# Forgetting attention: the blocks of queries 0 and 1, then 2 and 3, of a pair of heads scored in one go

**Profiler page.** One profiled execution on the slowest core, in us unless ns is written; L12 is line 12 of the kernel. 1 busy time (PEld: TensorE's weight loads), 2 busy tenths in 40 slices (PEclk: granted clock), 3 DMA queues, 4 the chain that ended last, 5 costly groups with the idle time before them and its releaser, 6 DMA issues.

```text
span 1618.5 us, 23394 instructions
## 1 busy us (share of the span) xinstructions
PE 1585.6 (98%) x8332; PEld 1256.6 (78%) x8332; DVE 900.6 (56%) x1463; ACT 722.2 (45%) x1131; POOL 714.2 (44%) x406
## 2 busy tenths in 40 slices
PE   8899999999999999999999999999999999999998
PEld 7556688888888887666788888888887777888776
DVE  7787545554541123556466676621176864687765
ACT  6433544444432224544355555533335653445542
POOL 4433244344444444544344444444444543335531
PEclk9999999999999999999999999999999999999999
DMA  7211132332333332255322333233331553224541
GB/s 255 72 53 53 53 110 87 103 104 91 91 112 109 100 106 69 86 137 140 95 92 86 96 104 100 85 127 96 123 112 48 163 148 124 98 80 114 158 144 52
DMA packets 57580, 168.87 MB, mean 104 GB/s; under 512 B 10272, under 2 KB 10400, under 8 KB 57504
## 3 DMA queue, kind: packets, MB, share of 16 engines
q1 hardware_dynamic: 55968, 163.53, 33.1%
q10 hardware_dynamic: 1536, 4.33, 0.9%
HBM read 141.08 MB, written 2.10 MB: 88 GB/s over the span
## 4 chain that ended last, share of the span: by engine, by line
PE 79%; DVE 10%; issue 4%; SPq 3%; ACT 3%; POOL 1%; DMA 0%; DVEq 0%; ACTq 0%; POOLq 0%
PE banks L1977 22%; PE banks L1979 22%; PE banks L1978 22%; PE banks L2023 2%; PE banks L2024 2%; PE banks L2025 2%; SPq L666 2%; PE banks L2254 1%; PE banks L2582 1%; SPq L642 1%; PE banks L2169 1%; DVE roped L1767 1%; DVE chain L1560 1%; DVE qk L1768 1%; ACT prob_c L843 1%
## 5 line engine op out<-in xcount | busy, mean ns | idle before, releaser
L690 POOL TENSOR_TENSOR w_lo<-raw,w_hi 128x1024 fp32r<-128x1024 f32 x252 | 610.9, 2433 | 687.5 <-ACT w_hi L776 687.2
L1977 PE MATMUL banks<-xs_hi,w_hi 128*128 128x512 f32 (+2 forms) x1488 | 589.8, 396 | 5.1 <-DVE xs_lo L1622 1.6
L1979 PE MATMUL banks<-xs_hi,w_lo 128*128 128x512 f32 (+2 forms) x1488 | 576.4, 387 | 0.0
L1978 PE MATMUL banks<-xs_lo,w_hi 128*128 128x512 f32 (+2 forms) x1488 | 575.8, 387 | 0.0
L776 ACT ACTIVATE w_hi<-raw 128x1024 fp32r<-128x1024 f32 x255 | 263.7, 1052 | 234.9 <-PE banks L1979 196.5
L1977 PEld LDWEIGHTS banks<-xs_hi,w_hi 128*128 128x128 f32 x1488 | 279.5, 188 | 79.4 <-issue 22.8
L1979 PEld LDWEIGHTS banks<-xs_hi,w_lo 128*128 128x128 f32 x1488 | 279.4, 188 | 57.7
L1978 PEld LDWEIGHTS banks<-xs_lo,w_hi 128*128 128x128 f32 x1488 | 279.9, 188 | 52.4 <-issue 0.5
L1977 PE MATMUL banks<-hid_hi,w_hi 128*128 128x512 f32 x352 | 136.9, 389 | 0.0
L1979 PE MATMUL banks<-hid_hi,w_lo 128*128 128x512 f32 x352 | 136.9, 389 | 0.0
L1978 PE MATMUL banks<-hid_lo,w_hi 128*128 128x512 f32 x352 | 136.9, 389 | 0.0
(11 more groups left out here) (276 smaller groups left out, 1966.3 us busy)
## 6 DMA issues: line engine op xcount, KB each, us to landing
raw<-wstream SPq DMA_DIRECT2D x255, 512.0 KB, 3.6
swap_c<-prob_c SPq DMA_DIRECT2D x256, 64.0 KB, 2.0
swap_f<-prob_f SPq DMA_DIRECT2D x88, 80.0 KB, 2.1
x<-xT SPq DMA_DIRECT2D x4, 512.0 KB, 9.6
out<-pt SPq DMA_DIRECT2D x8, 256.0 KB, 2.1
memx<-memT SPq DMA_DIRECT2D x4, 256.0 KB, 5.0
ws_sb<-wsT ACTq DMA_DIRECT2D x2, 512.0 KB, 4.2
rope_sb<-rope ACTq DMA_DIRECT2D x2, 512.0 KB, 6.3
```

Of the source, the lines that this page charges most:

```text
L690: nc.gpsimd.tensor_tensor(w_lo[s][:].rearrange("p k c -> p (k c)"), raw[s][:], w_hi[s][:].rearrange("p k c -> p (k c)").bitcast(f32), SUB) ...
L1977: MM(dst, w_hi[slot][:, k, :], hi, start=start, stop=False)
L1978: MM(dst, w_hi[slot][:, k, :], lo, start=False, stop=False)
L1979: return MM(dst, w_lo[slot][:, k, :], hi, start=False, stop=stop)
```

**Starting point.**

| what | value |
|---|---|
| time, median of 3 (lowest, highest) | 1619.95 us (1619.63, 1620.65) |
| span of the profiled execution | 1618.5 us |
| TensorE (PE) busy | 1585.6 us, 98% |
| VectorE (DVE), ScalarE (ACT), GpSimd (POOL) busy | 56%, 45%, 44% |
| PE busy, 661 to 775 us, where the forgetting attention lies | all but 0.65 us up to 776 us |
| granted TensorE clock there | 1.00 |
| consecutive products there, start to start | 0.23 us |
| DVE mask; maxima of b0, b1, b2, b3 | 0.43; 0.42, 0.69, 0.96, 1.23 us |
| ACT one exponential of b0, b1, b2, b3, and the read of its sum | 0.36, 0.47, 0.58, 0.68 us, and 0.20 us |
| DVE a unit out of its bank; an output of a pair out of its bank | 0.68; 0.67 us |
| PE `fox_output` of one pair, start to the next instruction | 2.4 us |

**Reference program.**

```python
def forgetting_attention(q, k, v, cum_logf):
    ...
    for i in range(s // BLOCK_Q):
        q0 = i * BLOCK_Q
        kend = q0 + BLOCK_Q
        ...
        logits = jnp.einsum("bqhd,bkhd->bhqk", qb, kb).astype(jnp.float32) * scale
        logits = logits + cum_logf[:, :, q0:kend, None] - cum_logf[:, :, None, :kend]
        ...
        p = jax.nn.softmax(logits, axis=-1).astype(vb.dtype)
        outs.append(jnp.einsum("bhqk,bkhd->bqhd", p, vb))
```

**Patch.** Two lines change. The four blocks of a pair stood 0, 3, 6 and 10 triples behind the pair's start; they stand 0, 0, 7 and 7 behind it. The pairs' starts stay: (11,0), (12,5), (14,2), (16,0), (17,5), (19,2). VectorE's program takes a unit out of its bank early, between a block's maxima and inverses, where a block stands at triple 6 or 7; with two blocks there it now does so at the first of them alone.

```diff
-B_AT += [divmod(11 * KT + 40 * p // 3 + q, KT) for p in range(MT) for q in (0, 3, 6, 10)]
+B_AT += [divmod(11 * KT + 40 * p // 3 + q, KT) for p in range(MT) for q in (0, 0, 7, 7)]
...
-                        if j in FOX_UNITS and k >= KT - 2:
+                        if j in FOX_UNITS and i == (b_steps(j, KT - 2) + b_steps(j, KT - 1) + [None])[0]:
                             unit_down(j)
```

**Effect.** The edit hardly moved the run time (+0.19%).

The changed kernel takes 1622.73 us, the median of 11 executions (1620.75 to 1624.97), against 1620.01 us for the kernel before (11 executions, 1619.63 to 1620.95). The ratio is 1.0019, with a 95% interval of 1.0010 to 1.0028: a small loss, clear of zero. The profiled execution has a span of 1620.9 us, 2.4 us over that of before.

A forecast was written before the change was run, and what follows sets the result against it. TensorE was taken to bound the stretch at full clock. Waits of 5.2 us less gains of 2.1 and 0.6 us gave net +2.5 us; the forecast was 1622.6 us, between 1619.8 and 1625.4 us.

The forecast's parts named there:

- The bound: From 655 to 785 us: TensorE idles 0.65 us in 115 us at full clock, so its gains or waits move the end.
- the first pair's b1: First pair: b1 waits 1.9 us for ScalarE's copy of the memory transposes, which ends at 664.89.
- The waits: TensorE's new waits in the first, second, fifth and sixth pairs, where blocks are wanted before other engines are through: 5.2 us.
- the second's: Second pair: b1 needs the exponentials of b3, delayed by unit 11 and a memory output: 0.4 us.
- the values at (18,3): Fifth pair: TensorE wants unit 17 for `fox_values` after 5.6 us of scores and triples, and waits 2.5 us.
- the sixth's b0: Sixth pair: b0 waits 0.4 us for keys of unit 18, behind b3's exponentials and a pair's output.
- The chain forecast for the fifth pair: Fifth pair on VectorE: unit 17 is out 7.6 us after b0's start, 8.1 with the lag left by b3.
- The gain: Fewer breaks in TensorE's stream of products: 2.1 us, and perhaps 0.6 us of idle time at the stretch's end.
- twelve breaks: Of 24 breaks in TensorE's stream of products 12 go, at 0.21 us a break.
- two new ones: Two breaks come, as `fox_values` at units 16 and 18 loses a neighbour; with these the gain is 2.1 us.
- 0.6 us of idle time at the end: End of the stretch: perhaps 0.6 us of TensorE's idle time goes too.
- The strongest way to the other side: Slack swallows fifth and sixth pairs' waits, a merge saves 0.35 us: 2.3 us against 4 us, 1618.2 us; no chance given.

**Why the prediction was right.**

**The main cause.** The changed kernel is 2.7 us slower because TensorE, which bounds this stretch, now waits twice where it didn't: 2.24 us at (18,3) for VectorE to take unit 17 out of its bank, and 1.72 us behind the first pair's b0 for ScalarE to copy the memory attention's transposes; with the first of them its clock also fell to half, which cost 1.46 us in the profiled execution. With VectorE taking unit 17 out ahead of b1, and the first pair's two blocks apart again, the same kernel took 1617.42 us, 5.3 us less than the change and 2.7 us less than the kernel before. Each wait was also made alone in the kernel before: the first took it to 1623.36 us, the second to 1622.82 us.

**The bound.** That TensorE sets the end here, and that its waits and gains pass to the end one for one, held: over seven kernels, the change and six variants with single blocks or one take-out moved, the stretch of one profiled execution from the first pair's first score to the last pair's output moved by -2.8 to +2.9 us, and the median followed it within 0.4 us in five of them and within 1.4 us in the two others (the change with unit 17 taken out early, and the kernel before with the first pair's b1 moved up).

**The waits.** Predicted were 1.9, 0.4, 2.5 and 0.4 us, 5.2 in all. Late starts in the trace were 1.95 us (the first pair's b1), 0.29 us (the second's), 2.35 us (the values at (18,3)) and 0.37 us (the sixth's b0, by its wait for the keys of unit 18), and besides 0.39 and 0.17 us where b1 of the third and fifth pairs waited for exponentials: 5.5 us. The sixth's b0 started 0.18 us late in the kernel before already (740.20 to 740.71, where other blocks start 0.33 us behind a product), so 5.4 us of this is new. The chain forecast for the fifth pair, 8.1 us from b0's start to the end of the take-out, measured 732.34 - 724.48 = 7.9 us.

**The gain was sized too small.** The prediction counted 0.21 us for each of twelve breaks, 2.1 us after two new ones, and 0.6 us of idle time at the end. It left out that a block's scores cost less behind scores than behind products: b0 and b1 together took 1.09 us, alone 0.49 and 0.75; b2 and b3 with nothing between them took 687.99 - 685.88 = 2.11 us, alone 1.02 and 1.30. So a merge of b0 and b1 gives 0.36 us and one of b2 and b3 in the second pair 0.42; where an output stands between b2 and b3, or the memory attention's transposes between the first pair's b0 and b1, it is 0.21. By these rows the twelve merges give 5 x 0.36 + 0.42 + 6 x 0.21 = 3.5 us.

The new breaks cost less than the 0.21 us each of the prediction at (16,3), where `fox_values` now stands alone between products:

```profile
711.97 0.39 PE L1979 MATMUL banks<-xs_hi,w_lo 128*128 128x512 f32 x1
712.20 0.60 PE L2146 MATMUL banks<-cst,vst 128*128 128x128 f32 x4
712.55 0.48 PE L1977 MATMUL banks<-xs_hi,w_hi 128*128 128x512 f32 x1
712.87 0.40 PE L1978 MATMUL banks<-xs_lo,w_hi 128*128 128x512 f32 x1
```

It adds 712.87 - 711.97 - 2 x 0.23 = 0.44 us; behind b1, in the kernel before, it added 0.38 (1.80 us from product to product with both, 710.84 to 712.64, against 1.42 with a b1 alone). So this break costs under 0.1 us; the one at (18,3) some 0.2 (with unit 17 taken out early, the fifth pair won 0.2 us, where two merges of 0.57 us together, less b1's wait of 0.17, would give 0.4). Less 0.3 us for the two, plus 0.7 us of idle time at 759 us, the gain is 3.9 us and not 2.7. Products of the same number in the two traces bear the terms out pair by pair: against the kernel before, the changed one lost 1.5 us over the first pair, won 0.5, 0.2 and 0.5 over the next three, lost 3.5 over the fifth, won 0.35 over the sixth and 0.7 at the idle time. And where both long waits were taken away, and with them one merge, the kernel gained 2.7 us with about 1.1 us of small waits still in it.

The Trainium skill (TensorEngine Tiling (Array Packing), Key Properties) has a rule of this kind: changing the tiling mode, not just the tile, drains the engine. The trace agrees on the way in: 64-row scores start 0.33 us behind a 128-row product, `fox_values`, which has 128 rows like the products, 0.23 us, the products' own pitch. On the way back it doesn't single the rows out: the second product starts 0.32 to 0.34 us behind the first after either. What costs the 0.1 us there, no run here isolates.

**The clock was not in the prediction at all.** It called the clock full and kept it there. In the profile of the change the granted clock was 1.00 until TensorE had stood idle for some 2 us, then 0.50 (1.2 GHz) for some 3.4 us, 0.2 of them still in the wait, and the same work took 3.76 us in place of the 2.30 it took with unit 17 taken out early. The Trainium skill (TensorE: Matmul & The Clock Gate, HAM oscillation) tells of the array starting at half rate behind a wait, though its case has longer waits than this one. The Trainium skill (TensorE: Matmul & The Clock Gate, Terms) puts the penalty at about the throttled time times 1 - K/N, the share of the clock that is not granted. By that the 3.4 us would cost an estimated 1.7 us; measured were 1.46. One undersized term and one missing term nearly cancelled: 5.4 + 1.5 - 3.9 = 3.0 us by the terms, 2.79 us in the trace, 2.5 us predicted. The 0.2 us between the first two is not accounted for. The total was right in part by luck. (The forecast of 1622.6 us is besides 0.15 us over the prediction's own sum: 1619.95 + 2.5 = 1622.45.)

**The strongest way to the other side**, that later slack would swallow the waits and a merge would save 0.35 us, was half true: the merges of b0 and b1 with nothing between them do save that, but no slack swallowed a wait that stood in TensorE's order. Where the fifth pair's long chain cost next to nothing (1620.45 us, with its b1 alone moved up in the kernel before), it was because 3.3 us of TensorE's own work stood ahead of the wait.

**What stays open.** One thing is how often the clock falls. Of three profiles with the 2.24 us wait it fell in two (the change, and the change with the first pair apart) and held in one (the wait made alone in the kernel before), and of three with the 1.72 us wait it fell in none. With the first pair apart the executions stood in two groups, 1619.06 to 1619.59 and 1621.46 to 1622.21 us; the upper one held the profile with the low clock. Their means differ by 2.4 us, more than the 1.46 us read from the trace. With the 1.72 us wait made alone, the executions also spread, over 2.2 us. That the clock makes these spreads was only argued from single profiles, and the mean granted clock of each execution speaks for it plainly in one kernel alone. With the first pair apart, it was 0.998 or 0.999 in the lower group and 0.996 to 0.998 in the upper. With the 1.72 us wait made alone, the five executions from 1623.20 us up all had 0.998, no less than the fast ones; with the 2.24 us wait made alone, four of the five from 1623.9 us up had 0.997 and four of the six below had 0.996. This mean also differs among executions of the kernel before, from 0.996 to 0.999, without any trend in their times. So it stays open what makes the executions with a long wait spread.

**What to carry to other kernels.**

When several engines walk one list of positions, moving an entry reorders all of them. Before merging two blocks, follow each engine's own order to the next thing the bounding engine needs: what now stands ahead of it there, and how much of the bounding engine's own work covers it. Here a bank's take-out put in front of the second block's chain, and one pair left apart, turned a loss of 2.7 us into a gain of 2.7 us. A break in a stream of products costs little (0.2 us here, 0.4 us where the same kind of work could have joined), and the twelve merges gave 0.3 us each on average, so a single new wait of 2 us undoes about seven of them, and more where it costs TensorE its clock.

**What the runs showed of the hardware that was not expected.**

A wait of 2.24 us was enough for the granted clock to be found at 0.50 when TensorE went on, for 3.4 us, in two profiles; in a third profile with a wait of the same length, it stayed at 1.00. So a wait of this length costs 2.24 us in one execution and 3.7 us in another of much the same kernel, and one profile doesn't tell which is usual. The same holds at 60 to 70 us, where all eight kernels run the same code: the granted clock's mean there was 0.83 in five of the eight profiles and 1.00 in three, among them that of the kernel before, with TensorE about as idle just before (busy 0.3 of the 2 us from 60 us on, in the change and in the kernel before alike).

Scores behind scores started 0.14 us after the last two matmuls of the block before (709.18 to 709.32), where a product behind the same two started 0.24 us after (708.68 to 708.92 in the kernel before).
